# Dilated sliding-window attention on Trainium2: queries and keys stored residue by residue

## The edit

Queries and keys of the groups with dilation 4 and 16 are written residue by residue within each 128 x d tokens, by strided reads of the rope products and of `kF`. Score blocks are then 128 contiguous columns. Halo keys of these groups are loaded in token order into one new buffer `hkt` and copied by ScalarE in residue order into `kb`, in the group of the unit's last query block. The load of a halo is issued later, after the copy of the one before, and only two instead of three are loaded at the start.

```diff
+            hkt = sb(st, "hkt", [128, T], BF16)
+            s_hk = sig("swa_halo_key_by_residue")
...
+            def unit_cols(tile, g, r, n):
+                at = n * 128 * SWA[g][1] + r * 128
+                return tile[:, at:at + 128]
+            def by_residue(tile, g, at, tb):
+                d = SWA[g][1]
+                if g == 0:
+                    return tile[:, at + tb * 512:at + (tb + 1) * 512]
+                U, u0 = 128 * d, tb * 512 % (128 * d) // d
+                at += tb * 512 // U * U
+                return tile[:, at:at + U].rearrange("p (r u) -> p r u", r=d)[:, :, u0:u0 + 512 // d]
+            def by_token(block, g):
+                return block.rearrange("p (u r) -> p r u", r=SWA[g][1]) if g else block
...
+            def halo_place(u):
+                return u // 3 * 2 + units[u][1] - 1
             def halo_load(u):
-                if u >= 3:
+                if g and u > 1:
+                    sy.wait_ge(s_hk.sem, s_hk.b + halo_place(u))
+                elif u >= 3:
                     sy.wait_ge(s_s.sem, s_s.b + 4 * (u - 2))
-                s_kh[g].land(sy.dma_start(out=kb[g][:, 0:H], in_=ZTskh[row:row + 128, T - H:T]))
+                s_kh[g].land(sy.dma_start(out=hkt[:, 0:H] if g else kb[0][:, 0:H], in_=ZTskh[row:row + 128, T - H:T]))
...
-                for u in range(3):
+                for u in range(2):
                     halo_load(u)
...
-                    if x.kind == "q" and x.tb == 2 and x.m0 >= 2 and x.m0 < 11:
+                    if x.kind == "k" and x.tb == 3 and x.m0 >= 1 and x.m0 < 11:
                         halo_load(x.m0 + 1)
...
-                        m_ = te.matmul(pb[:, k * 128:(k + 1) * 128], lhsT=kv[:, r, (n + half) * 128:(n + half + 1) * 128],
-                                       rhs=qs[:, r, n * 128:(n + 1) * 128], start=False, stop=k == 3)
+                        m_ = te.matmul(pb[:, k * 128:(k + 1) * 128], lhsT=unit_cols(kb[g], g, r, n + half),
+                                       rhs=unit_cols(qb[u % 2], g, r, n), start=False, stop=k == 3)
...
-                s_kc.up(se.activation(out=kb[g][:, H + y.tb * 512:H + (y.tb + 1) * 512], in_=kF[y.ri % 2][:], func=AF.Copy))
+                s_kc.up(se.activation(out=by_residue(kb[g], g, H, y.tb), in_=by_token(kF[y.ri % 2][:], g), func=AF.Copy))
+            def halo_scalar(u):
+                g = units[u][1]
+                H = geometry(g)[1]
+                se.wait_ge(s_kh[g].sem, s_kh[g].b + 16 * (u // 3 + 1))
+                if u >= 3:
+                    se.wait_ge(s_s.sem, s_s.b + 4 * (u - 2))
+                s_hk.up(se.activation(out=kb[g][:, 0:H].rearrange("p (r u) -> p r u", r=SWA[g][1]),
+                                      in_=by_token(hkt[:, 0:H], g), func=AF.Copy))
...
+                    if x.kind == "q" and x.tb == 3 and units[u][1]:
+                        halo_scalar(u)
...
-                    dst = qb[y.m0 % 2][:, sl]
+                    dst = by_residue(qb[y.m0 % 2], g, 0, y.tb)
...
-                    dst = kb[g][:, H + y.tb * 512:H + (y.tb + 1) * 512]
+                    dst = by_residue(kb[g], g, H, y.tb)
...
-                m_ = ve.tensor_tensor(out=dst, in0=t1[:], in1=t2[:], op=ALU.add)
-                s_fin.up(m_)
+                if y.kind == "k" and y.n:
+                    s_fin.up(ve.tensor_tensor(out=dst, in0=t1[:], in1=t2[:], op=ALU.add))
+                else:
+                    s_fin.up(ve.tensor_tensor(out=dst, in0=by_token(t1[:], g), in1=by_token(t2[:], g), op=ALU.add))
```

More of the change, by code:

```diff
@@ L1626, in scores_tensor @@
                 B = 4 * u + b
-                qs = qb[u % 2][:, :].rearrange("p (u dd) -> p dd u", dd=d)
-                kv = kb[g][:, 0:H + T].rearrange("p (u dd) -> p dd u", dd=d)
+                if b == 0 and g:
+                    te.wait_ge(s_hk.sem, s_hk.b + halo_place(u) + 1)
+                elif b == 0:
+                    te.wait_ge(s_kh[0].sem, s_kh[0].b + 16 * (u // 3 + 1))
                 if b == 0:
-                    te.wait_ge(s_kh[g].sem, s_kh[g].b + 16 * (u // 3 + 1))
                     te.wait_ge(s_kc.sem, s_kc.b + n_rows[u])
```

## The program it belongs to

```python
def _dilated_prompt(q, k, v, window, dil):
    # query t reads keys t - m*dil, m = 0..window//dil
    def split(t):   # dil residue subsequences, in blocks of 128
        return t.reshape(B, nb * blk, dil, H, E).transpose(0, 2, 1, 3, 4).reshape(B, dil, nb, blk, H, E)
    def with_prev(t):
        prev = jnp.concatenate([jnp.zeros_like(t[:, :, :1]), t[:, :, :-1]], axis=2)
        return jnp.concatenate([prev, t], axis=3)
    qb = split(q) * (E ** -0.5)
    kk, vv = with_prev(split(k)), with_prev(split(v))
    s = jnp.einsum('brnqhe,brnkhe->brnhqk', qb, kk)      # band mask, softmax, times vv
```

## The kernel as it stood

| | |
|---|---|
| time, median of 3 (lowest, highest) | 3327.04 us (3326.45, 3327.11) |
| span of the profiled execution, slowest core | 3342.5 us |
| spans of the eight cores | 3305.5 to 3342.5 us |
| TensorE (PE) busy | 3112.5 us, 93% |
| VectorE (DVE) busy | 1373.2 us, 41% |
| ScalarE (ACT) busy | 920.8 us, 28% |
| mean granted TensorE clock, dies 0 and 1 | 0.975, 0.976 |
| chain of waits that ended last | PE 88%, DMA 4% |

### Its profile

How to read it: one execution, slowest core, us unless ns; L and a number is a source line. 1 busy time by engine, 2 the same in 40 slices (tenths; PEclk the granted TensorE clock), 3 DMA queues, 4 the chain that set the end, 5 groups by cost and what they waited for, 6 DMA issues and landing times.

```text
span 3342.5 us, 50924 instructions; the slowest of 8 cores (3305.5 to 3342.5 us)
## 1 busy us (share of the span) xinstructions
PE 3112.5 (93%) x18292; PEld 1555.8 (47%) x18609; DVE 1373.2 (41%) x2108; ACT 920.8 (28%) x1509; POOL 85.5 (3%) x137
## 2 busy tenths in 40 slices
PE   2999999689999999896999997999999999999998
PEld 1555555245444455443545553544444444444443
DVE  1457775244310254473756734522222222222333
ACT  3567774012311344211222234211111111111111
POOL 0000000000000000000010000000000000000000
PEclk9999999799999999898999998999999999999999
DMA  8455445865441100499899716731222213136553
GB/s 205 121 176 145 125 121 104 219 158 165 133 110 36 26 14 33 70 173 170 144 158 168 131 32 159 186 78 38 50 46 41 55 34 61 35 61 110 204 196 119
DMA packets 167779, 368.35 MB, mean 110 GB/s; under 512 B 80243, under 2 KB 115748, under 8 KB 148132
## 3 DMA queue, kind: packets, MB, share of 16 engines
q1 hardware_dynamic: 115576, 240.28, 25.9%
q0 software_dynamic: 49648, 108.00, 20.6%
q10 hardware_dynamic: 2312, 16.81, 1.2%
HBM read 398.84 MB, written 121.63 MB: 156 GB/s over the span
## 4 chain that ended last, share of the span: by engine, by line
PE 88%; DMA 4%; issue 2%; DVE 2%; ACT 2%; SPq 1%; another core or an unknown queue 1%; DVEq 0%; ACTq 0%
PE bank L2474 20%; PE bank L1675 11%; PE bank L2598 7%; PE bank L2480 7%; PE bank L1198 7%; PE bank L545 5%; PE bank L985 5%; PE bank L425 5%; PE bank L991 4%; PE bank L2110 2%; PE bank L979 2%; PE bank L977 2%; PE bank L1640 1%; PE bank L523 1%; PE bank L415 1%
## 5 line engine op out<-in xcount | busy, mean ns | idle before, releaser
L1675 PE MATMUL bank<-hTo,ringB 128*128 128x512 bf16 x1886 | 439.2, 385 | 37.9 <-DMA ringB<-w 22.4
L2508 DVE TENSOR_TENSOR mg<-bank,sg 128x512 f32<-128x512 f32 (+1 forms) x240 | 140.6, 586 | 661.9 <-PE bank L2480 639.4
L2474 PE MATMUL bank<-hTo,ringB 128*128 128x512 bf16 x1498 | 345.6, 380 | 9.0 <-issue 6.8
L2474 PE MATMUL bank<-hTo,ringA 128*128 128x512 bf16 x1496 | 343.8, 379 | 2.4 <-issue 0.2
L2493 ACT ACTIVATE sg<-bank 128x512 f32<-128x512 f32 (+1 forms) x240 | 122.9, 512 | 782.6 <-PE bank L2474 782.2
L1675 PEld LDWEIGHTS bank<-hTo,ringB 128*128 128x128 bf16 x1920 | 190.1, 100 | 260.7 <-issue 50.3
L2474 PEld LDWEIGHTS bank<-hTo,ringB 128*128 128x128 bf16 x1536 | 150.0, 98 | 187.9 <-issue 9.5
L2474 PEld LDWEIGHTS bank<-hTo,ringA 128*128 128x128 bf16 x1536 | 149.6, 98 | 179.4
L425 PE MATMUL bank<-khr,hr 128*128 128x512 bf16 x724 | 173.4, 379 | 9.4 <-DVE G L674 3.6
L545 PE MATMUL bank<-ringA,hTr 128*128 128x512 bf16 x765 | 178.2, 387 | 0.4 <-issue 0.3
L1815 DVE TENSOR_TENSOR t2s<-bank,actA 64x512 f32<-64x512 f32 x192 | 132.2, 688 | 5.9
(11 more groups left out here) (411 smaller groups left out, 4297.8 us busy)
## 6 DMA issues: line engine op xcount, KB each, us to landing
xr<-xs SPq DMA_DIRECT2D x48, 1024.0 KB, 7.0
s_s<-c SPq DMA_DIRECT2D x72, 512.0 KB, 18.0
actA<-xs SPq DMA_DIRECT2D x32, 1024.0 KB, 6.4
Zs<-stg SPq DMA_DIRECT2D x69, 256.0 KB, 3.7
ringB<-w POOLq DMA_DIRECT2D x32, 512.0 KB, 13.8
y_own<-actA ACTq DMA_DIRECT2D x16, 1024.0 KB, 4.1
ringB<-wgm POOLq DMA_DIRECT2D x8, 1536.0 KB, 11.0
ringA<-wgm POOLq DMA_DIRECT2D x8, 1536.0 KB, 11.0
```

Of the source, the lines that this page charges most:

```text
L1675: m_ = te.matmul(b_main[x.gi % 3][:, :], lhsT=wch[:, n % 4, c, :], rhs=hTo[:, x.tb, c, :], start=c == 0, stop=c == NCH - 1)
L2474: m_ = te.matmul(bank[n % 4][:, 0:N], lhsT=wgt[k][:, br, c, :], rhs=rhs, start=c == 0, stop=c == NCH - 1)
L2508: d = br_ok.up(ve.tensor_tensor(out=dst[:, 0:N], in0=bank[4 + n % 4][:, 0:N], in1=sg[n % 3][:, 0:N], op=ALU.mult))
```

## On the chip

About level: a run takes 0.37% less time than it did.

| | before | after |
|---|---|---|
| time, median of 14 runs each (lowest) | 3327.82 us (3321.77) | 3317.66 us (3307.71) |
| ratio, 95% interval | | 0.9963 [0.9952, 0.9974] |
| span of the profiled execution, slowest core | 3342.5 us | 3311.4 us |
| its own time | | 3312.73 us |
| PE, DVE, ACT busy (us) | 3112.5, 1373.2, 920.8 | 3106.7, 1388.6, 947.7 |

The change makes the kernel 0.37% faster: 12 us, where 26 were forecast. The two profiled executions lie 31 us apart because that of before was a long one of its kind, so the gain is taken from the ratio and not from the spans.

A forecast was written before the change was run, and what follows sets the result against it. The prediction took TensorE to set the pace of the attention stage. 31 us saved on strided reads, less 3 for VectorE and 2 for the weight wait, made 26 us, so 3301 us, range 3291 to 3319.

The forecast's parts named there:

- what TensorE saves on strided reads: Attention-stage score multiplies: contiguous blocks take 0.38 us per four at every dilation, saving 8 and 23.4 us, together 31.
- 44 strided additions: VectorE's rope additions in the attention stage: about 0.4 us more each, 17 us over the stage; 3 us taken back.
- the tight ones: Units running dilation-16 scores: VectorE near its limit, 36.13 of 44 us busy, some 4 us waiting for denominators.
- about 2 us fall into the wait for weights: TensorE's 22.4 us wait for projection weights: transfers end it, not TensorE, so about 2 us of gain go there.
- The strongest way to the other side: Late dilation-16 halo loads, 15 us over their lead in three later units: ScalarE delays probabilities, about 3335 us; slower 0.06.

The follow-up runs named there:

- second pair of profiles: Kernel before and changed kernel, both unchanged, run and profiled again on one chip: 0.9997 and 0.9974 of the time before.

## Looking back

### Why the time fell by 12 us and not by 26

The attention stage runs in twelve units, one for each head slot and dilation: the projections of one unit, and between them the scores and values of the unit before. Its transfers are projection weights, values, halo keys, stored key rows and 84 copies of rows of the decode caches, whose results the stage does not use.

The main cause of the gain: score multiplies that read contiguous columns. Four multiplies of dilation 16 went from 1.11 to 0.39 us. The main cause of the shortfall: the transfers of this stage, which a faster TensorE catches up with. With the 84 copies of cache rows left out of both kernels the change is worth 25.2 us (3309.34 to 3284.19); with them it is worth 12 (ratio 0.9963), and 9 on another chip (0.9974).

**The prediction sized what TensorE saves on strided reads at 31 us.** Right. Without the cache copies the units in which dilation-16 scores run fell from 40.4 to 34.6 us and those with dilation-4 scores from 55.8 to 53.8; with the two at the end of the stage that is 31.3 us.

**It said that 44 strided additions cost VectorE 0.4 us each and TensorE 3 us in all.** The first half is right: a strided addition took about 1.06 us instead of 0.69, and VectorE's busy time in the stage rose by 15 us. The second is mis-sized and misplaced: it measured 7.3 us. The units with the dilation-16 scores, which were named as the tight ones, lost nothing, as TensorE was busy all through their 34.6 us. The row read for them, VectorE busy 36.13 of 44 us, belongs to the stretch after: where the dilation-16 scores ran, VectorE was busy 28.73 of 46. The units after them grew from 39.5 to about 42 us, three times. There VectorE first waits 4.1 us for the denominators and normalises for 4.6, and works off its backlog with the longer additions while TensorE waits 2.2 us for its sums: the timeline points to this backlog, and not to the busy share. With the additions contiguous again and all else as in the change, the first two of these units took 39.5 us again on nearly all cores; the third, 41.6 in the mean, came out of late waits.

**It said that about 2 us fall into the wait for weights, since transfers end it.** This is the step that failed. It looked only at the one wait that the kernel before showed, in the third unit. In the second pair of profiles that one did swallow the 2 us of its unit (79.6 to 79.3 us); in the first pair it did not (80.0 to 76.0). The prediction left out that faster units bring TensorE sooner to weights whose transfers get no faster, although the two stretches it read had a transfer share of 1.00 and 0.86. The shortened stage has the same 85 MB per core to move. The weights of the eleventh unit took 12 to 48 us to land before and 17 to 61 after, and TensorE came to them 50 us after their issue instead of 57. So new waits of 4.5 to 10.8 us appeared before or early in the eleventh unit, on three of eight cores in one profile and on six in the other; the kernel before had none there on any core in two profiles. The cores with the longest of these waits were the slowest three in both profiles, and the slowest core is the metric. On them the tenth and eleventh units together took 9 to 13 us longer than the 76.5 us of the other cores, where the records are complete. So: 31 - 7 = 24 us (25 measured without the copies), less 2 us in the early wait, if it swallows them, and some 10 on the cores that set the time, makes 12. Of the 14 us that are missing from the forecast, 4 are VectorE's and some 10 those of the late waits; this split is an estimate.

**The strongest way to the other side, halo keys of dilation 16 that arrive too late for ScalarE's copy,** did not happen: the copy took 4.0 us, and ScalarE was not idle before it on any core in either profile. With nothing changed but the score reads, and so with no halo copy at all, the kernel met the same late waits for weights.

Two more runs fit this: the transfers, and not VectorE, now hold the end. With VectorE's additions contiguous again the kernel took 0.9974 [0.9948, 0.9999] of the time before, and with the contiguous reads alone 0.9966 [0.9939, 0.9993]: neither is told apart from the full change (0.9963, and 0.9974 on another chip; neither time was taken beside these two runs), though each spares VectorE's 7 us. In both, the ninth and tenth units took 60 and 44 us instead of 54 and 35: the tenth ended in waits for weights, and in the ninth TensorE waited up to 9.2 us on a core for key rows whose earlier stores had not landed. What was given back on one engine went into the next wait.

What stays open: whether it is the bytes of the copies or their order that delays the weights, and why some cores wait and others do not. Copies spread differently over the stage, or weights asked for earlier, were not tried.

### What to carry to other kernels

When an engine is sped up, ask for every queue that feeds it whether its work fits into the shorter stretch, not only whether it waits today; here the transfers had a share of 0.82 to 1.07 in units in which nothing waited for them, and they were the next limit. The price of a slower operation on a second engine is read where that engine comes out of a stall with a backlog, not where its busy share is highest. And where the slowest of several cores is the metric, a wait that strikes only some of them can still set the time: here it took about 10 of 24 us, by the estimate above.

### What the runs showed of the hardware

- TensorE paid for the stride of bf16 operands already at 8 bytes: four multiplies took 0.38 us with contiguous columns, 0.63 with every 4th element and 1.11 with every 16th. With every 16th a single multiply took 0.42 us instead of 0.22 and its weight load 0.15 instead of 0.10, so queries and keys both paid. The Trainium skill ("SBUF — State Buffer", Door 1: The DMA port swizzle) says that accesses to one 16-byte line run at full bandwidth if it is hit at least twice, so that bf16 may stride by 8 elements for free; for TensorE's reads this trace does not agree, and the measurement decides.
- VectorE took nearly the same for both strides: additions of 512 columns with f32 sources 16 bytes apart took 1.08 us in the mean and with sources 64 bytes apart 1.05, some 0.37 us or 0.7 ns per column above the contiguous 0.69. The Trainium skill ("Vector Engine (DVE) Microarchitecture Reference", Measured stream behaviour on trn2) puts a port that hops at every element at about 0.65 cycle more per element, 0.68 ns at its 0.96 GHz; by this rule, worked out as an estimate of 0.35 us for 512 columns, the trace agrees. The same section puts small steps higher than large ones; between 16 and 64 bytes the trace shows 0.03 us of that.
- ScalarE's strided copy of 2,048 bf16 columns took 3.98 us, its contiguous f32 pass over as many columns 1.91 us; a key cast of 512 f32 columns went from 0.63 us to 1.07 with every 16th element and 1.12 with every 4th. A copy of 512 bf16 columns with every 4th element took 0.67 us.
- The same 512 KB load of weights, the one that the eleventh unit starts with, landed 6 to 9 us after its issue with the cache copies left out, and 12 to 61 us after it with them.
- A wait costs more than itself. After 9.9 us of waiting for weights the granted clock of TensorE was the lower of the two levels (1.2 instead of 2.4 GHz) for part of the time, and the sixteen multiplies behind the wait took 6.20 us instead of 3.62; the mean granted clock was 0.94 in the unit that ended with the wait and 0.90 in the one after it:

```profile
1844.54 6.20 PE L1702 MATMUL bank<-hTo,ringB 128*128 128x512 bf16 x16 [9.91 <-DMA ringB<-w]
```
